# Squares split between ScalarE and VectorE, weight loads behind other loads, and a new order of issue, in a hybrid convolution layer with a ConvFFN

### What does this kernel compute?

```python
def _layer(x, buf_a, buf_b, buf_f, norm_mix_g, w_in, w_conv_a, b_conv_a, gn_a_g, gn_a_b,
           w_conv_b, beta_a, beta_b, w_out, norm_ffn_g, w_up, w_conv_f, w_down):
    h = _rmsnorm(x, norm_mix_g)
    proj = jnp.einsum('ntd,dc->ntc', h, w_in)  # (N,T,IN_COLS)
    a_val, a_gate, b_gate, c_gate, b_in = jnp.split(
        proj, [A_WIDTH, 2 * A_WIDTH, 2 * A_WIDTH + B_WIDTH, 2 * A_WIDTH + 2 * B_WIDTH], axis=-1)
    # group A: Conformer convolution module
    u = a_val * jax.nn.sigmoid(a_gate)
    ua, nbuf_a = _causal_dwconv(u, buf_a, w_conv_a)
    ya = jax.nn.silu(_head_layernorm(ua + b_conv_a, gn_a_g, gn_a_b)) * beta_a
    # group B: short gated convolution
    z = c_gate * b_in
    zb, nbuf_b = _causal_dwconv(z, buf_b, w_conv_b)
    yb = b_gate * zb * beta_b
    x = x + jnp.einsum('ntc,cd->ntd', jnp.concatenate([ya, yb], axis=-1), w_out)
    # ConvFFN channel mixer
    h = _rmsnorm(x, norm_ffn_g)
    up = jnp.einsum('ntd,df->ntf', h, w_up)  # (N,T,2*D_FF)
    upc, nbuf_f = _causal_dwconv(up, buf_f, w_conv_f)
    gate, val = jnp.split(upc, 2, axis=-1)
    x = x + jnp.einsum('ntf,fd->ntd', jax.nn.silu(gate) * val, w_down)
    return x, nbuf_a, nbuf_b, nbuf_f
```

### What does the change do?

- Of the four pairs of squares of each of the first two chunks, ScalarE made all; now ScalarE makes pairs 0 and 2, and VectorE pairs 1 and 3 (`sqv`). Each side has a semaphore of its own.
- The second half of the third chunk's squares was folded by GpSimd; now VectorE folds it (`foldv`).
- The second load of branch A's weights (`ldwa(1)`, and so those queued behind it) waited for the first one to have landed; now it waits for the second half of the first chunk's x.
- The loads of the output weights (`ldwo`) waited for the spread of the second chunk's u; now they wait for that of the first, and they stand earlier in GpSimd's list.
- The lists of all five engines have a new order; the start of each is shown.

```diff
@@ TensorE, Np(i, q)
-            e.wait_ge(s_qp, 4 * i + q + 1)
+            e.wait_ge((s_qa, s_qv)[q % 2], 2 * i + q // 2 + 1)
@@ TensorE's list
-        cb(); Np(0,0); Np(0,1); Np(0,2); Np(0,3); A(0,0,'g'); Np(1,0); Np(1,1); A(0,0,'v'); Np(1,2); Np(1,3); A(0,1,'g'); A(0,1,'v'); A(0,2,'g')
+        Np(0,0); Np(0,1); Np(0,2); Np(0,3); cb(); A(0,0,'g'); Np(1,0); A(0,0,'v'); Np(1,1); Np(1,2); Np(1,3); A(0,1,'g'); A(0,1,'v'); A(0,2,'g')
         A(0,2,'v'); A(1,0,'g'); A(1,0,'v'); A(1,1,'g'); A(1,1,'v'); A(0,3,'g'); A(0,3,'v'); A(1,2,'g'); A(1,2,'v'); A(1,3,'g'); A(1,3,'v')
...
@@ ScalarE's list
-        cbc(); sqp(0,0); sqp(0,1); sqp(0,2); sqp(0,3); rt(1,0); sqp(1,0); sqp(1,1); sqp(1,2); sqp(1,3); rt(1,1); tab_silu(); th(0,0); th(0,1)
...
+        sqp(0,0); sqp(0,2); rt(1,0); cbc(); sqp(1,0); sqp(1,2); rt(1,1); tab_silu(); th(0,0); th(0,1); th(0,2); th(1,0); th(1,1); th(0,3); th(1,2)
...
@@ VectorE
+        def sqv(i, q):
+
+            n, w = CHUNKS[i][0], 2 * CHUNKS[i][0] * (q % 2)
+            e.wait_ge((d_xe if i else d_x)[q // 2], 16)
+            if 4 * i + q > 1:
+                e.wait_ge(s_Np, 4 * i + q - 1)
+            x = x_rows(i, q // 2)[:, w:w + 2 * n]
+            e.tensor_tensor(out=square_pair(i, q), in0=x, in1=x, op=ALU.mult).then_inc(s_qv, 1)
+
+        def foldv(i):
+
+            n = CHUNKS[i][0]
+            q, a = squares(1, i, 1), sums(1, i)[:, 0:n]
+            e.wait_ge(s_q[1], 2)
+            e.tensor_tensor(out=q[:, 0:2 * n], in0=q[:, 0:2 * n], in1=q[:, 2 * n:4 * n], op=ALU.add).then_inc(s_fv, 1)
+            e.wait_ge(*folded(1, i, 0))
+            e.wait_ge(s_fv, 1)
+            e.tensor_tensor(out=a, in0=a, in1=q[:, 0:n], op=ALU.add).then_inc(s_fv, 1)
...
@@ VectorE's list
-        setup(0); setup(1); wc_half(); m1(0,0); m1(0,1); m1(0,2); m1(0,3); m1(0,4); m1(0,5); m1(0,6); m1(0,7); m1(1,0); m1(1,1); m1(1,2); uu(0,0)
-        uu(0,1); m1(1,3); m1(1,4); m1(1,5); m1(1,6); m1(1,7); uu(0,2); mkL(0); mkL(1); uu(1,0); mkL(2); uu(1,1); mkL(3); uu(0,3); uu(1,2); uu(1,3)
...
+        setup(0); setup(1); wc_half(); sqv(0,1); sqv(0,3); m1(0,0); m1(0,1); m1(0,2); m1(0,3); m1(0,4); m1(0,5); m1(0,6); m1(0,7); sqv(1,1)
+        sqv(1,3); m1(1,0); m1(1,1); m1(1,2); uu(0,0); m1(1,3); m1(1,4); uu(0,1); m1(1,5); m1(1,6); m1(1,7); mkL(0); uu(0,2); mkL(1); mkL(2); uu(1,0)
...
@@ GpSimd
         def ldwa(c):
             if c == 1:
-                e.wait_ge(d_wa[0], 16)
+                e.wait_ge(d_x[1], 16)
...
         def ldwo(q):
             if q == 0:
-                e.wait_ge(d_u4[1], 256)
+                e.wait_ge(d_u4[0], 256)
...
@@ GpSimd's list
-        ldwb(1); ldwb(2); ldwb(3); halo(0); w0(0,0); w0(0,1); w0(0,2); w0(0,3); zhalo(0); w0(1,0); halo(1); w0(1,1); fold(1,2,0); fold(1,2,1)
...
+        ldwb(1); ldwb(2); ldwb(3); halo(0); w0(0,0); w0(0,1); w0(0,2); w0(0,3); zhalo(0); w0(1,0); ldwo(0); ldwo(1); ldwo(2); ldwo(3); halo(1)
...
@@ SyncE's list
-        ldx(0,0); ldx(0,1); ldx(1,0); ldx(1,1); sp(0); ldx(2,0); ldx(2,1); sp(1); ldzs(); ldxr(0,0); ldxr(0,1); ldxr(1,0); ldx(3,0); ldx(3,1); sp(2)
...
+        ldx(0,0); ldx(0,1); ldx(1,0); ldx(1,1); sp(0); ldx(2,0); ldx(2,1); sp(1); ldzs(); ldxr(0,0); ldxr(0,1); ldx(3,0); ldxr(1,0); ldx(3,1); sp(2)
...
```

More of the change, by code:

```diff
@@ L356, in build @@
     s_q = {1: sem("square1"), 2: sem("square2")}
-    s_qp = sem("square_pair")
+    s_qa = sem("square_pair_act")
     s_r = {1: sem("root1"), 2: sem("root2")}
@@ L378, in build @@
     s_dset = sem("dve_set")
+    s_qv = sem("square_pair_dve")
+    s_fv = sem("fold1_dve")
     s_ss = {1: sem("sum1"), 2: sem("sum2")}
@@ L426, in folded @@
             return s_ss[kind], summed(kind, i)
-        return s_fp[kind], 4 * (i - (2 if kind == 1 else 0)) + 2
+        if kind == 2:
+            return s_fp[2], 4 * i + 2
+        return s_fp[1], 4 * (i - 2) + (2 if i == 2 else 0)
     block = ctx.enter_context(nc.Block())
@@ L656, in _ @@
[L656 to L663, removed]
@@ L664, in _ @@
-        A(5,1,'v'); N(2,2); va(4,0); A(5,2,'g'); A(5,2,'v'); va(4,1); A(5,3,'g'); A(5,3,'v'); B(4,0,'i'); B(4,0,'g'); cv(4,2); cv(4,3); B(4,1,'c')
-        B(4,1,'i'); B(4,1,'g'); B(4,2,'c'); B(4,2,'i'); B(4,2,'g'); ce(4,2); ce(4,3); B(4,3,'c'); B(4,3,'i'); B(4,3,'g'); va(4,2); va(4,3); O(3,0)
-        O(3,1); O(3,2); O(3,3); O(3,4); O(3,5); O(3,6); O(3,7); cv(5,0); cv(5,1); B(5,0,'c'); B(5,0,'i'); B(5,0,'g'); ce(5,0); ce(5,1); B(5,1,'c')
+        B(0,3,'g'); B(1,0,'c'); B(1,0,'i'); B(1,0,'g'); B(1,1,'c'); cv(0,0); cv(0,1); ce(0,0); B(1,1,'i'); ce(0,1); B(1,1,'g'); va(0,0); va(0,1)
@@ new lines, in _ @@
+        B(1,2,'c'); B(1,2,'i'); N(1,2); B(1,2,'g'); cv(0,2); cv(0,3); B(1,3,'c'); ce(0,2); ce(0,3); B(1,3,'i'); va(0,2); va(0,3); B(1,3,'g')
+        A(2,0,'g'); cv(1,0); cv(1,1); A(2,0,'v'); ce(1,0); ce(1,1); A(2,1,'g'); A(2,1,'v'); va(1,0); va(1,1); A(2,2,'g'); A(2,2,'v'); A(2,3,'g')
+        A(2,3,'v'); cv(1,2); cv(1,3); B(2,0,'c'); ce(1,2); ce(1,3); B(2,0,'i'); va(1,2); va(1,3); B(2,0,'g'); O(0,0); O(0,1); O(0,2); O(0,3); O(0,4)
+        N(1,3); O(0,5); O(0,6); O(0,7); cv(2,0); cv(2,1); ce(2,0); B(2,1,'c'); ce(2,1); va(2,0); B(2,1,'i'); A(3,0,'g'); A(3,0,'v'); A(3,1,'g')
@@ new lines, in _ @@
+        A(3,1,'v'); N(2,0); A(3,2,'g'); A(3,2,'v'); va(2,1); A(3,3,'g'); A(3,3,'v'); B(2,1,'g'); cv(2,2); B(2,2,'c'); cv(2,3); B(2,2,'i')
+        B(2,2,'g'); ce(2,2); ce(2,3); B(2,3,'c'); B(2,3,'i'); B(2,3,'g'); va(2,2); va(2,3); O(1,0); O(1,1); N(1,4); O(1,2); O(1,3); O(1,4); O(1,5)
+        O(1,6); O(1,7); cv(3,0); cv(3,1); ce(3,0); B(3,0,'c'); A(4,0,'g'); A(4,0,'v'); ce(3,1); A(4,1,'g'); A(4,1,'v'); N(2,1); va(3,0); A(4,2,'g')
+        A(4,2,'v'); va(3,1); A(4,3,'g'); A(4,3,'v'); cv(3,2); B(3,0,'i'); B(3,0,'g'); cv(3,3); B(3,1,'c'); B(3,1,'i'); B(3,1,'g'); B(3,2,'c')
@@ new lines, in _ @@
+        B(3,2,'i'); B(3,2,'g'); ce(3,2); ce(3,3); B(3,3,'c'); B(3,3,'i'); B(3,3,'g'); va(3,2); va(3,3); O(2,0); O(2,1); N(1,5); O(2,2); O(2,3)
+        O(2,4); O(2,5); O(2,6); O(2,7); cv(4,0); cv(4,1); ce(4,0); B(4,0,'c'); A(5,0,'g'); A(5,0,'v'); ce(4,1); A(5,1,'g'); A(5,1,'v'); N(2,2)
+        va(4,0); A(5,2,'g'); A(5,2,'v'); va(4,1); A(5,3,'g'); A(5,3,'v'); B(4,0,'i'); B(4,0,'g'); cv(4,2); cv(4,3); B(4,1,'c'); B(4,1,'i')
+        B(4,1,'g'); B(4,2,'c'); B(4,2,'i'); B(4,2,'g'); ce(4,2); ce(4,3); B(4,3,'c'); B(4,3,'i'); B(4,3,'g'); va(4,2); va(4,3); O(3,0); O(3,1)
@@ L667, in _ @@
+        O(3,2); O(3,3); O(3,4); O(3,5); O(3,6); O(3,7); cv(5,0); cv(5,1); B(5,0,'c'); B(5,0,'i'); B(5,0,'g'); ce(5,0); ce(5,1); B(5,1,'c')
         B(5,1,'i'); B(5,1,'g'); N(2,3); B(5,2,'c'); B(5,2,'i'); va(5,0); va(5,1); B(5,2,'g'); B(5,3,'c'); cv(5,2); cv(5,3); B(5,3,'i'); B(5,3,'g')
@@ L722, in sqp @@
                 e.wait_ge(s_Np, 4 * i + q - 1)
-            e.activation(out=square_pair(i, q), in_=x_rows(i, q // 2)[:, w:w + 2 * n], func=AF.Square).then_inc(s_qp, 1)
+            e.activation(out=square_pair(i, q), in_=x_rows(i, q // 2)[:, w:w + 2 * n], func=AF.Square).then_inc(s_qa, 1)
         def rt(kind, i):
@@ L882, in _ @@
[L882 to L897, removed]
@@ L898, in _ @@
-        s0(2,1); uc(3,1,0); sf(2); uc(3,1,1); sr(3,0); sr(3,1); sr(3,2); ug(3,1); s0(3,0); s0(3,1)
+        sqp(0,0); sqp(0,2); rt(1,0); cbc(); sqp(1,0); sqp(1,2); rt(1,1); tab_silu(); th(0,0); th(0,1); th(0,2); th(1,0); th(1,1); th(0,3); th(1,2)
+        th(1,3); bc(0,0); bg(0,0); bc(0,1); bg(0,1); bc(0,2); bg(0,2); bc(0,3); bg(0,3); bc(1,0); bg(1,0); bc(1,1); yc(0,0); sq(1,2,0); yc(0,1)
+        ys(0,0); ys(0,1); sq(1,2,1); bg(1,1); tab_root(); lr(0,0); lr(0,1); bc(1,2); rt(1,2); tab_silu(); sl(0,0); sl(0,1); yc(0,2); yc(0,3)
@@ new lines, in _ @@
+        bg(1,2); bc(1,3); ys(0,2); ys(0,3); tab_root(); lr(0,2); lr(0,3); bg(1,3); tab_silu(); sl(0,2); sl(0,3); yc(1,0); yc(1,1); th(2,0); ys(1,0)
+        ys(1,1); th(2,1); tab_root(); lr(1,0); lr(1,1); tab_silu(); th(2,2); sl(1,0); sl(1,1); th(2,3); sq(1,3,0); yc(1,2); yc(1,3); bc(2,0)
+        ys(1,2); ys(1,3); sq(1,3,1); tab_root(); lr(1,2); lr(1,3); bg(2,0); tab_silu(); sl(1,2); sl(1,3); sq(2,0,0); tab_root(); rt(1,3); sq(2,0,1)
+        yc(2,0); yc(2,1); ys(2,0); bc(2,1); ys(2,1); lr(2,0); tab_silu(); th(3,0); sl(2,0); sq(1,4,0); th(3,1); tab_root(); rt(2,0); tab_silu()
@@ new lines, in _ @@
+        th(3,2); sq(1,4,1); th(3,3); tab_root(); lr(2,1); bg(2,1); tab_silu(); sl(2,1); yc(2,2); bc(2,2); yc(2,3); bg(2,2); ys(2,2); ys(2,3)
+        bc(2,3); bg(2,3); tab_root(); lr(2,2); lr(2,3); tab_silu(); sl(2,2); sl(2,3); tab_root(); rt(1,4); sq(2,1,0); yc(3,0); sq(2,1,1); yc(3,1)
+        ys(3,0); bc(3,0); tab_silu(); th(4,0); ys(3,1); sq(1,5,0); th(4,1); tab_root(); rt(2,1); lr(3,0); sq(1,5,1); lr(3,1); tab_silu(); sl(3,0)
+        th(4,2); sl(3,1); yc(3,2); th(4,3); bg(3,0); yc(3,3); bc(3,1); bg(3,1); bc(3,2); bg(3,2); ys(3,2); ys(3,3); bc(3,3); bg(3,3); tab_root()
@@ new lines, in _ @@
+        lr(3,2); lr(3,3); tab_silu(); sl(3,2); sl(3,3); tab_root(); rt(1,5); sq(2,2,0); yc(4,0); sq(2,2,1); yc(4,1); ys(4,0); bc(4,0); tab_silu()
```

(49 more changed lines are left out.)

44 lines of the change are left out of this document (9 added, 35 removed).

### What did one profiled run look like?

One profiled execution on the slowest core, in us unless ns is written; L12 is line 12 of the kernel. 1 busy time (PEld: TensorE's weight loads), 2 busy tenths in 40 slices (PEclk: granted clock), 3 DMA queues, 4 the chain that ended last, 5 costly groups with the idle time before them and its releaser, 6 DMA issues.

```text
span 780.6 us, 14822 instructions; the slowest of 8 cores (775.1 to 780.6 us)
## 1 busy us (share of the span) xinstructions
PE 752.3 (96%) x4962; PEld 406.2 (52%) x4962; DVE 551.2 (71%) x707; ACT 377.2 (48%) x567; POOL 256.9 (33%) x315
## 2 busy tenths in 40 slices
...
GB/s 182 159 235 176 229 171 151 181 138 135 132 227 135 203 188 41 44 78 32 34 59 31 32 61 32 31 59 34 30 56 32 113 267 1 134 69 142 27 89 136
DMA packets 38682, 84.01 MB, mean 108 GB/s; under 512 B 9536, under 2 KB 20288, under 8 KB 38464
## 3 DMA queue, kind: packets, MB, share of 16 engines
...
HBM read 79.92 MB, written 19.71 MB: 128 GB/s over the span
## 4 chain that ended last, share of the span: by engine, by line
PE 88%; DMA 4%; issue 3%; DVE 2%; ACT 1%; POOL 1%; DVEq 0%; ACTq 0%; POOLq 0%; SPq 0%
PE ps L595 39%; PE ps L633 21%; PE ps L489 14%; PE ps L571 7%; DMA arena<-wina 3%; PE ps L610 3%; PE ps L532 3%; DVE arena L972 1%; DMA arena<-xt 1%; POOL arena L1249 1%; DVE arena L961 0%; PE ps L554 0%; PE ps L547 0%; DVE arena L1065 0%; ACT arena L716 0%
## 5 line engine op out<-in xcount | busy, mean ns | idle before, releaser
L595 PE MATMUL ps<-arena 128*128 128x512 bf16 x1408 | 308.1, 378 | 0.0
L1084 DVE SCALAR_TENSOR_TENSOR arena<-ps,arena 128x1020 f32<-128x1020 f32 x176 | 222.4, 1277 | 26.9 <-ACT arena L805 17.9
L595 PEld LDWEIGHTS ps<-arena 128*128 128x128 bf16 x1408 | 135.2, 97 | 162.5
L489 PE MATMUL ps<-arena 128*128 128x384 bf16 (+1 forms) x960 | 160.3, 323 | 8.1 <-DMA arena<-wina 5.5
L633 PE MATMUL ps<-arena 128*128 128x512 bf16 (+2 forms) x880 | 162.6, 347 | 0.0
L1324 POOL TENSOR_TENSOR arena<-arena 128x1020 bf16<-128x1020 f32 x44 | 103.6, 2354 | 123.6 <-DVE arena L1084 120.5
L805 ACT ACTIVATE arena<-ps,arena 128x1020 f32<-128x1020 f32 x88 | 97.6, 1109 | 88.3 <-PE ps L595 87.7
L489 PEld LDWEIGHTS ps<-arena 128*128 128x128 bf16 x960 | 91.9, 99 | 68.8 <-issue 17.0
L633 PEld LDWEIGHTS ps<-arena 128*128 128x128 bf16 x880 | 83.1, 98 | 78.5 <-issue 0.6
L1101 DVE TENSOR_TENSOR arena<-ps,arena 128x512 f32<-128x512 f32 (+2 forms) x40 | 24.4, 610 | 91.4 <-PE ps L633 91.4
L849 ACT ACTIVATE arena<-arena 128x512 f32<-128x512 f32 (+2 forms) x39 | 22.3, 571 | 127.1 <-DVE arena L1101 127.1
...
## 6 DMA issues: line engine op xcount, KB each, us to landing
...
```

Source lines behind the costliest of these rows:

```text
L489: ins = e.matmul(ps[:, b, 0:n], lhsT=wt[:, k, off:off + 128], rhs=hT[i % 2][:, k, 0:n], start=(k == 0), stop=(k == 7))
L595: ins = e.matmul(ps[:, b, :], lhsT=wv[:, k, 128 * gv:128 * gv + 128], rhs=h2T[:, k, c0:c0 + 512], start=(k == 0), stop=(k == 7))
L1084: e.scalar_tensor_tensor(out=ac, in0=ps[:, b:b + 2, k:k + OW], scalar=wf(j, gv, k), in1=ac, op0=ALU.mult, op1=ALU.add).then_inc(s_ut, 1)
```

### How fast was the old version?

| | before |
|---|---|
| time, median of 3 runs | 782.64 us (781.09 to 850.77) |
| profiled execution, its own time | 782.12 us |
| its span (slowest core; all cores 775.1 to 780.6) | 780.6 us |
| TensorE busy (matmul) | 752.3 us, 96% |
| VectorE busy | 551.2 us, 71% |
| ScalarE busy | 377.2 us, 48% |
| GpSimd busy | 256.9 us, 33% |
| mean granted TensorE clock, median of each die | 0.997, 0.998 |

### What did the forecast say?

The prediction took TensorE to bound the kernel, busy 752.3 of 780.6 us. It summed -2.8 us at the start and -0.4 us from later small waits: 782.6 - 3.2 = 779.4 us, range 776.8 to 783.0 us.

### Did it help?

The edit hardly moved the run time (+0.19%).

The changed kernel took 782.72 us (median of 20 runs), the kernel before, run beside it, 781.3 us (20 runs). The ratio is 1.0019, with a 95% interval of 1.0012 to 1.0025: slower by about 1.4 us. Ratios, intervals, and means and ranges over runs leave out the executions in which the cores of a die ran at a lower granted clock (0.82 to 0.93 on the slowest core, for 821 to 928 us), while medians in us take all. The profiled execution's span is 781.3 us on the slowest core, and 779.2 us on average of the eight; before they were 780.6 and 778.2 us.

What follows compares the result with a forecast made beforehand.

Steps and rivals of the forecast that it cites:

- within 2%: Whole kernel: time within 2% of the kernel before, chance 0.97; faster by over 2% 0.01, slower 0.02.
- the new order should be worth a few tenths at most: After about 27.6 us: changes to ScalarE, VectorE or GpSimd meet a full TensorE, so little is gained there.
- a gain of 0.4 us: Behind the start: small waits later in the kernel shrink, worth -0.4 us.
- -2.8 us at the start: Start: 3.5 us of weight waits covered, 0.7 us of that taken back, leaving -2.8 us.
- 3.5 us of such waits: Start: branch A's later weights, issued some 4 us earlier, cover two TensorE waits, 1.45 + 2.04 = 3.5 us.
- the 0.7 us set against them: Start: taken back for loads competing with the second chunk's x and for its need of eight scaled rows.
- the prediction's own way to the other side: Start: early weight loads slow the second chunk's x by more than 4 us, TensorE waits, about 784 us; no separate chance.
- 17.02 us: Start: when the second chunk's x arrives in the kernel before, with which the early weight loads would compete.
- the scaled rows 0.7 us earlier: Start, second chunk: splitting the squares over two engines starts the last five scaled rows about 0.7 us earlier.

Runs made afterwards that it cites:

- a second profile with the old start: Kernel before with only the first small tap moved two wide taps forward in VectorE's list: 782.58 us, ratio 1.0017 (1.0003 to 1.0032).
- the two other edits: Changed kernel with the small taps put behind wide taps again and branch A's second weights waiting for the first; these alone: 780.73 us, ratio 0.9993.

### Why was the prediction wrong?

The prediction was 779.4 us, 3.2 us less than before; the kernel became 1.4 us slower (782.72 against 781.3 us, ratio 1.0019). The time lies in the range of 776.8 to 783.0 us, and "within 2%" was right, but the direction was not. Of the 4.6 us between forecast and result, the feed-forward stage, where no loss was expected, accounts for 1.8; the greater part is the gain at the start that did not come.

**The main cause of the longer time is one call in VectorE's new list.** In the feed-forward stage VectorE makes wide taps, which read PSUM banks that TensorE wants back, and small ones, which do not. The first small tap, which depends on ScalarE's small result, was put two places ahead, in front of wide taps. VectorE idled 2.62 us on it, and TensorE then waited 1.61 us for a bank. The stage took 337.6 us instead of 335.8 on average of the cores. With that call alone moved in the kernel before, the stage took 337.2 us and the ratio was 1.0017 (1.0003 to 1.0032). With that call and the small tap behind it put back in the changed kernel, the stage took 336.1 us and the kernel 781.11 us, ratio 1.0000 (0.9986 to 1.0015). Either way the move is worth 1.4 to 1.5 us of the stage, and about the whole loss in the time, which goes by the slowest core. On the mean core it is somewhat over half of the loss (see below).

**The step that failed first: "the new order should be worth a few tenths at most".** The argument was that TensorE is full after 27.6 us, so that whatever the other engines do meets a full TensorE. The remark on the profile before, that where TensorE is busy for nearly all of a stretch the other engines' idle time costs nothing, is wrong in the same way: here 2.62 us of VectorE's idle time cost 1.61 us of TensorE's. A full TensorE means only that the banks came free in time under the old order. It is no margin for a new one: VectorE was busy for 9.4 of the 10 us from 310 to 320 on one core before, and for 7.2 of them after, as its in-order list turned one early call into 2.62 us of idleness. I counted the new order only as a gain of 0.4 us and did not read the moved calls of that stage against what each waits for.

**Why the small tap also took long.** It took 2.37 us after, where the same call took 0.39 before. In the trace it starts at 320.45, inside a GpSimd multiplication of two SBUF inputs that runs from 320.26 for 2.35 us, and ends at 322.82, 0.2 us behind that one's end at 322.61. In the kernel before with the call moved, no such multiplication ran beside it, and it took 0.40 us. The Trainium skill, in "SBUF — State Buffer", section "SBUF: two separate sides", says that a VectorE instruction with two SBUF inputs and a GpSimd instruction that reads SBUF contend for a shared port pair: the one that starts first holds it for its whole instruction, and the other one blocks. The trace agrees (2.37 us against 0.39 and 0.40). This part is read from traces and wasn't isolated by a run; where the call stood cost 1.4 us without it.

**The second failed step: -2.8 us at the start.** The reading that TensorE waits for branch A's weights was right, and those waits did go, from 2.3 us to none on average of the cores. But the forecast took 3.5 us of such waits from the slowest core alone, and the larger mistake was the 0.7 us set against them. ScalarE's first copy of branch B, the first landmark behind the start, came 1.5 us later (42.5 against 41.0 us on average, and 40.5 in a second profile with the old start), for two reasons:

- The early weight loads hold up x. With the loads alone put early in the kernel before, ScalarE's last pair of squares of the second chunk started at 21.5 us and not at 18.9; with them alone put back in the kernel after, at 18.5 and not 21.2. That is 2.6 to 2.7 us, either way, and the load of x itself landed 2.7 to 3.6 us later. This was the prediction's own way to the other side; it asked for more than 4 us, and less did. Its figure for when x arrives, 17.02 us, is that of the chunk's first half; the second half was the one held up. The Trainium skill, "DMA: Bandwidth & Descriptors", section "Issuing engines are not separate DMA queues", says that transfers of all issuing engines run on the same 16 DMA engines and interleave. The trace agrees as far as it goes: with the weights issued early from GpSimd's queue, the x from SyncE's landed at 21.1 us, and without at 17.4.
- The split of the squares gained nothing. I expected the scaled rows 0.7 us earlier. The four pairs share two buffers, and the new order puts TensorE's sum of the second pair behind a projection of 2.04 us, so that VectorE waited 3.08 us for the buffer. With that sum put back ahead of the projection (on top of the two other edits) the wait was 1.25 us and ScalarE's root, which ends the chunk's norm, came 0.8 us earlier. Even so it stood at 22.0 us, not ahead of the 21.5 of the kernel before. What holds it there no run shows.

**Part of what the start lost came back behind it.** From the first copy of branch B to the output projection the cores took 53.9 us instead of 56.1. On average 1.0 us of waits for branch B's weights and 0.7 us for the output weights went. Early loads of branch A are not what it hangs on in the changed kernel: with them put back it was 53.9 us too. The start is later, which leaves these weights more time, and the output weights are issued about 11 us earlier; neither was run by itself. I had read the trace of one core (the slowest), whose 5.5 us of waits for branch A's weights are the largest of all eight and which had none for the others. So over the eight cores the profiled change sums to: start +1.5, up to the output projection -2.2, up to the feed-forward stage +0.2, the stage +1.8, the end -0.3, together +1.0 us of mean span.

**One profile understates the cost.** The profiled execution of the kernel before was an unusually long one, 778.2 us of mean span where its 56 runs beside the experiments have 776.4 on average and none over 777.8. In a second profile with the same start and mixer as before, the first copy of branch B came at 40.5 us and the stretch behind it took 55.0. Against that one the start lost 2.0 us and won back 1.1. Over all runs the mean core's span grew from 776.4 to 779.1 us, by about 2.6 (the 779.1 is from an earlier set of runs). The slowest core lost less, 1.4 us. With small taps, loads and the sum put back in turn the mean span went to 777.4, 777.1 and 776.7 us, so these three moves make nearly all of it, and the rest of the change is worth about 0.3 us or nothing.

**What stays open.** Whether the early loads win or lose in the time of the slowest core: alone in the kernel before they gave 1.0006 (0.9993 to 1.0019), while the mean core lost 1.0 us (777.5 against 776.4). Also open is why the slowest core lost less than the mean one. The fold on VectorE and the earlier output weights were not run by themselves.
